# Reordering the weight-load and modulation schedule around attention, projection and routing

## What was changed

Attention: the first layer-1 ada unit is multiplied late in the last six steps, the second one after the loop instead of within it; and in these steps the output projection of a head comes behind the next head's transposes instead of ahead of the product with V. Projection: layer-1 ada units 1, 2 and 3 are multiplied between the projection's halves; the transposes of tile 0 move ahead of the last half, in both layers. Routing: unit 4 is multiplied ahead of the position sums, unit 5 behind the table products. Loads: units 0 to 5 all pass through one place, each load behind the product before it; experts 0 and 1 are loaded during attention, expert 2 after the projections, expert 3 after unit 5. GpSimd's three square roots for heads stand together behind the store of the modulation rows. The part left out below only gives every group of semaphores the same names.

```diff
--- before.py
+++ after.py
@@ -50,16 +50,16 @@
 
 ADA_ORDER = [(0, u) for u in (0, 2, 1, 3, *range(4, ADA_UNITS))] + [(1, u) for u in range(ADA_UNITS)]
 ADA_AT = {unit: n + 1 for n, unit in enumerate(ADA_ORDER)}
-BETWEEN = {1: [(0, 4), (0, 5), (0, 6)], 2: [(0, 7), (0, 8), (0, 9)], 3: [(0, 10), (0, 11)], 4: [(1, 0), (1, 1)]}
-SPOTS = {1: (1, 3, 5), 2: (1, 3, 5), 3: (1, 4), 4: (1, 4)}
-
-
-PLACES = {"Q0": 0, "Q1": 24, "A0": 48, "A1": 64, "A2": 80, "C1": 24, "B0": 0, "B1": 16, "B2": 32}
+BETWEEN = {1: [(0, 4), (0, 5), (0, 6)], 2: [(0, 7), (0, 8), (0, 9)], 3: [(0, 10), (0, 11)], 4: [(1, 0)]}
+SPOTS = {3: (1, 3, 5), 2: (1, 4), 1: (4,)}
+
+
+PLACES = {"Q0": 0, "Q1": 24, "A0": 48, "A1": 64, "A2": 80, "B0": 0, "B1": 16, "B2": 32}
 PLACE = {("qkv", u): f"Q{u % 2}" for u in range(4)}
 PLACE.update({("ada", 0, u): place for u, place in ((0, "A0"), (2, "A1"), (1, "A2"), (3, "A0"))})
 PLACE.update({("ada", 0, u): ("A1", "A2", "A0")[(u - 4) % 3] for u in range(4, ADA_UNITS)})
 PLACE.update({("out", 0, 0): "A0", ("out", 0, 1): "A1"})
-PLACE.update({("ada", 1, u): place for u, place in enumerate(("A2", "C1", "A2", "C1", "A0", "A1"))})
+PLACE.update({("ada", 1, u): "A2" for u in range(6)})
 PLACE.update({("ada", 1, 6): "B0", ("ada", 1, 7): "B1", ("ada", 1, 8): "B2", ("out", 1, 0): "A0", ("out", 1, 1): "A1",
               ("ada", 1, 9): "A2", ("ada", 1, 10): "B0", ("ada", 1, 11): "B1"})
 LANDED, _sum = {}, {}
...
@@ -339,10 +339,10 @@
             if l == 0:
                 at = [(3, 0), (3, 0), (4, 0), (3, 1)][u] if u < 4 else (3, 3)
             else:
-                at = [(4, 0), (4, 0), (1, 1), (1, 2), (1, 3), (7, 0), (2, 0), (7, 0), (3, 0), (2, 0), (7, 0), (2, 0)][u]
+                at = [(4, 0), (1, 1), (1, 2), (1, 3), (7, 0), (6, 0), (2, 0), (7, 0), (3, 0), (2, 0), (7, 0), (2, 0)][u]
             return bank[at[0]][:, P * at[1]:P * at[1] + P]
 
-        ADA_AFTER = {(0, 1): (0, 2), (0, 3): (0, 1), (1, 1): (1, 0), (1, 9): (1, 6), (1, 10): (1, 7), (1, 11): (1, 9)}
+        ADA_AFTER = {(0, 1): (0, 2), (0, 3): (0, 1), (1, 9): (1, 6), (1, 10): (1, 7), (1, 11): (1, 9)}
         ADA_AFTER.update({(0, u): (0, u - 1) for u in range(4, ADA_UNITS)})
 
         def turn_in(part, j):
@@ -419,21 +419,19 @@
                 load("out", 0, half)
             after_ada(0, 11)
             load("ada", 1, 0)
-            sp.wait_ge(qkv_ps, 18)
-            load_expert(0, 0)
-            sp.wait_ge(qkv_ps, 24)
-            load("ada", 1, 1)
-            for u in (2, 3):
-                after_ada(1, u - 2)
+            for e in range(2):
+                sp.wait_ge(qkv_ps, 18 + 6 * e)
+                load_expert(0, e)
+            for u in range(1, 4):
+                after_ada(1, u - 1)
                 load("ada", 1, u)
             sp.wait_ge(proj_ps, 6)
+            load_expert(0, 2)
             for u in (4, 5):
+                after_ada(1, u - 1)
                 load("ada", 1, u)
-            after_ada(1, 3)
-            load_expert(0, 1)
             after_ada(1, 5)
-            for e in (2, 3):
-                load_expert(0, e)
+            load_expert(0, 3)
             for l in range(2):
                 sp.wait_ge(words_done, l + 1)
                 for half in range(2):
@@ -600,11 +598,10 @@
                 spread(mem.lnscale[:, :], l, 4, i, lnscale_in)
                 spread(mem.lnshift, l, 3, i, lnshift_in)
 
-            head_root()
             store_m(0, 4, ADA_UNITS, ADA_AT[0, 11])
             pool.wait_ge(router_ready, 4)
             norm_rows(0, 0)
-            for _ in range(2):
+            for _ in range(3):
                 head_root()
             pool.wait_ge(pv_ps, STEPS)
             for i in range(2):
@@ -808,7 +805,7 @@
                 buf = mem.qkv[w % 2]
                 pe.wait_ge(rope_done, w + 1)
                 pe.wait_ge(qkv_sb, 6 * w + 6)
-                pe.wait_ge(ada_done, (4, 5, 7, 8, 10, 11, 12, 13)[head])
+                pe.wait_ge(ada_done, (4, 5, 7, 8, 10, 11, 12, 12)[head])
                 if head == 7:
                     pe.wait_ge(head_sb, 3)
                 if head >= 1:
@@ -867,7 +864,7 @@
 
             pe.wait_ge(ctx_in, 32)
             for u in range(1, 5):
-                spots = SPOTS[u]
+                spots = SPOTS[len(BETWEEN[u])]
                 for s in range(6):
                     g = 6 * (u - 1) + s
                     if s % 3 == 0:
@@ -881,12 +878,12 @@
                         qkv_group(u, s)
                     if s in spots:
                         ada(*BETWEEN[u][spots.index(s)])
-                    if u == 4 and s >= 1:
-                        project_head(s - 1)
                     if g >= 1:
                         pv(g - 1)
                     if u == 4:
                         turn_head(s)
+                        if s >= 1:
+                            project_head(s - 1)
             pd_transposes(STEPS - 1)
             turn_head(6)
             project_head(5)
@@ -977,30 +974,34 @@
 
             def mixer_to_experts(l):
 
-                project(l, 1, (2, 3))
-                project(l, 2, (6, 7))
+                project(l, 1, (2, 3), (0,))
+                if l == 0:
+                    pe.wait_ge(proj_used, 2)
+                    ada(1, 1)
+                project(l, 1, (2, 3), (1,))
+                project(l, 2, (6, 7), (0,))
                 pe.wait_ge(norm_ready, 6 * l + 4)
-                pe.wait_ge(proj_used, 6 * l + 2)
                 turn(0, (4, 5), strided=True)
                 if l == 0:
                     ada(1, 2)
+                project(l, 2, (6, 7), (1,))
+                if l == 0:
+                    ada(1, 3)
                 pe.wait_ge(norm_ready, 6 * l + 5)
                 wait_turn(pe, TURN_ROUTE[l], 0)
                 turn(1, (4, 5), strided=True)
                 if l == 0:
                     pe.wait_ge(router_ready, 4)
+                pe.wait_ge(proj_used, 6 * l + 2)
                 router(l, 0)
                 wait_turn(pe, TURN_ROUTE[l], 1)
                 router(l, 1)
-                if l == 0:
-                    ada(1, 3)
                 pe.wait_ge(norm_ready, 6 * l + 6)
                 turn(2, (4, 5), strided=True)
                 wait_turn(pe, TURN_ROUTE[l], 2)
                 router(l, 2).then_inc(logits_ps, 1)
                 if l == 0:
                     ada(1, 4)
-                    ada(1, 5)
                     pe.wait_ge(tables_in, 16)
                 pe.wait_ge(msum_done, l + 1)
 
@@ -1024,6 +1025,8 @@
                             last = pe.matmul(dst if rest == 0 else dst.rearrange("p (r n) -> p r n", n=PAIRS),
                                              mem.row_hot[:, c, :], at, start=(c == 0), stop=(c == 2 * TILES - 1))
                     last.then_inc(table_ps, 1)
+                if l == 0:
+                    ada(1, 5)
 
             mixer_to_experts(0)
             mlp(0)
@@ -1646,7 +1649,7 @@
                 link(V.tensor_reduce(mem.words_f[:, :], mem.further.rearrange("p (h n) -> p h n", h=2), AX, ALU.add))
                 V.tensor_copy(mem.words[:, :], mem.words_f[:, :]).then_inc(words_done, 1)
                 if l == 0:
-                    for u in range(2, 6):
+                    for u in range(1, 6):
                         ada_add(1, u)
 
             def gt_evict(S, n, b):
```

More of the change, by code:

```diff
@@ L298, in build, with moe_sems @@
         dve_chain, act_chain, pool_chain = sem("dve_chain"), sem("act_chain"), sem("pool_chain")
-        def moe_sems(tag, fetches):
-            names = ("sidx", "gidx", *fetches, "gt_ps", "gt_act", "gt_dve", "u_ps", "sil", "act", "at_ps", "at_sb", "d_ps",
+        def moe_sems(tag):
+            names = ("sidx", "gidx", "gathered0", "gathered1", "gathered2", "gt_ps", "gt_act", "gt_dve", "u_ps", "sil", "act", "at_ps", "at_sb", "d_ps",
                      "o_act", "o_dve", "scattered", "o_free")
             return {n: sem(f"{n}_{tag}") for n in names}
-        main = [moe_sems(f"main{l}", ("gathered0", "gathered1")) for l in range(2)]
-        extra = moe_sems("extra", ("gathered2",))
+        main = [moe_sems(f"main{l}") for l in range(2)]
+        extra = moe_sems("extra")
         def passes(eng, l, S, first, body):
```

## The computation

```python
for i in range(DEPTH):                                   # DEPTH = 2
    sh_a, sc_a, g_a, sh_f, sc_f, g_f = _ada(c, w_ada[i], b_ada[i])     # silu(c) @ w_ada + b_ada, 6 x 1024
    h = _modulate(x, sh_a, sc_a)
    out = attention(h) @ w_o  if i == 0 else  fourier(h) @ w_out
    x = _post_norm(x, g_a * out, ln_gain[i, 0], ln_bias[i, 0])
    h = _modulate(x, sh_f, sc_f)
    moe = _hier_moe(h, ...)      # best of 4 groups, then best 2 of its 8 experts, 1024 -> 256 -> 1024
    x = _post_norm(x, g_f * moe, ln_gain[i, 1], ln_bias[i, 1])
```

## The kernel as it stood

| what | value |
|---|---|
| time, median of 3 | 1053.05 us (1052.24 to 1054.9) |
| profiled execution: its own time, its span | 1053.05 us, 1051.2 us |
| TensorE matmul busy | 832.2 us (79%) |
| VectorE / ScalarE / GpSimd busy | 329.7 / 166.2 / 159.0 us |
| moved by DMA | 318.11 MB, mean 303 GB/s |
| chain that ended last | PE 48%, DMA 35%, DVE 8%, issue 4% |
| in that chain: DMA of expert weights (up) / of ada weights | 24% / 6% |

### One profiled run, no edit

How to read it: one execution, slowest core, us unless ns; L and a number is a source line. 1 busy time by engine, 2 the same in 40 slices (tenths; PEclk the granted TensorE clock), 3 DMA queues, 4 the chain that set the end, 5 groups by cost and what they waited for, 6 DMA issues and landing times.

```text
span 1051.2 us, 13810 instructions
## 1 busy us (share of the span) xinstructions
PE 832.2 (79%) x4921; PEld 438.8 (42%) x4922; DVE 329.7 (31%) x803; ACT 166.2 (16%) x354; POOL 159.0 (15%) x245
## 2 busy tenths in 40 slices
PE   3899999988976889787778937997599878797740
PEld 2556565655473333333323325664433323232310
DVE  3013555555852111111111147347411110111117
ACT  1122222242001011101111012201101111101110
POOL 1032030311102021111011101001201111111010
PEclk9999999999976999999889977998599998999985
DMA  9993653295397498999999889554569999999831
GB/s 337 365 361 109 217 175 125 81 360 206 92 398 321 178 370 334 419 420 420 419 420 396 329 301 375 194 207 183 227 273 419 420 421 421 419 413 418 357 132 72
DMA packets 90242, 318.11 MB, mean 303 GB/s; under 512 B 13150, under 2 KB 26174, under 8 KB 65624
## 3 DMA queue, kind: packets, MB, share of 16 engines
q1 hardware_dynamic: 70016, 274.60, 66.1%
q0 software_dynamic: 13376, 22.16, 6.1%
q10 hardware_dynamic: 6808, 20.79, 5.2%
HBM read 315.82 MB, written 26.80 MB: 326 GB/s over the span
## 4 chain that ended last, share of the span: by engine, by line
PE 48%; DMA 35%; DVE 8%; issue 4%; ACT 2%; SPq 2%; POOL 1%; ACTq 0%; DVEq 0%; POOLq 0%
DMA ring<-in_w_expert_up 24%; PE psum L919 16%; PE psum L802 8%; PE psum L748 7%; DMA ring<-in_w_ada 6%; PE psum L941 4%; PE psum L697 3%; DMA arena<-h_scratch,gidx 2%; PE psum L906 2%; DMA arena<-y_scratch 1%; PE psum L774 1%; SPq L366 1%; PE psum L1088 1%; PE psum L853 1%; PE psum L831 1%
## 5 line engine op out<-in xcount | busy, mean ns | idle before, releaser
L919 PE MATMUL psum<-ring,arena 128*64 128x512 f32 x1088 | 268.0, 649 | 54.6 <-DMA ring<-in_w_expert_up 50.6
L919 PEld LDWEIGHTS psum<-ring,arena 128*64 128x64 f32 x1088 | 95.0, 149 | 223.8 <-issue 221.7
L941 PE MATMUL psum<-ring,arena 128*64 128x512 f32 x544 | 124.2, 598 | 30.9 <-DVE arena L1663 29.5
L1659 DVE TENSOR_TENSOR arena<-arena,psum 128x256 f32<-128x256 f32 x34 | 14.3, 422 | 311.6 <-ACT arena L1212 311.6
L802 PE MATMUL psum<-ring,hT 128*128 128x384 f32 x288 | 97.9, 494 | 0.0
L941 PEld LDWEIGHTS psum<-ring,arena 128*64 128x64 f32 x544 | 39.7, 136 | 92.0 <-issue 76.6
L578 POOL DMA_INDIRECT y_scratch<-arena,sidx x34 | 34.5, 1014 | 255.3 <-DVE arena L1669 255.3
L748 PE MATMUL psum<-ring,hT 128*128 128x512 f32 x160 | 69.5, 593 | 1.1 <-ACT hT L1285 0.7
L697 PE MATMUL psum<-ring,silu 128*32 128x128 f32 x1536 | 52.7, 296 | 21.5 <-DMA ring<-in_w_ada 21.2
L802 PEld LDWEIGHTS psum<-ring,hT 128*128 128x128 f32 x288 | 54.3, 194 | 34.9 <-issue 1.4
L1669 DVE COPY arena<-psum 128x512 f32<-128x512 f32 x34 | 23.5, 692 | 132.6 <-PE psum L941 132.6
(11 more groups left out here) (177 smaller groups left out, 780.4 us busy)
## 6 DMA issues: line engine op xcount, KB each, us to landing
ring<-in_w_expert_gate SPq DMA_DIRECT2D x64, 1024.0 KB, 12.7
ring<-in_w_expert_up SPq DMA_DIRECT2D x64, 1024.0 KB, 19.5
ring<-in_w_expert_down SPq DMA_DIRECT2D x64, 1024.0 KB, 21.2
ring<-in_w_ada SPq DMA_DIRECT2D x24, 2048.0 KB, 15.7
ring<-in_w_qkv SPq DMA_DIRECT2D x9, 1024.0 KB, 12.4
arena<-m_scratch POOLq DMA_DIRECT2D x12, 512.0 KB, 7.4
h_scratch<-h ACTq DMA_DIRECT2D x6, 1024.0 KB, 10.6
arena<-y_scratch ACTq DMA_DIRECT2D x6, 1024.0 KB, 7.9
```

The lines of the kernel that those rows point to most:

```text
L919: last = pe.matmul(bank[b][64 * e:64 * e + 64, :].rearrange("p (g n) -> p g n", g=2), mem.GT[b][:, c, 64 * e:64 * e + 64], w, start=(c == ...
L941: last = pe.matmul(bank[5 + half][64 * e:64 * e + 64, :], mem.actT[b][:, f, 64 * e:64 * e + 64], w[:, f, 512 * half:512 * half + 512], sta ...
```

## Forecast, written ahead of the run

It took TensorE and VectorE in turn (attention's end, projection), then routing, then layer 0's first gather as limits; attention -3, projection +4, routing -2, gather -5, layer 1 +1 gave -5 us, 1048.0 us, range 1043.0 to 1054.0.

## Measured

Slower: a run takes 0.87% more time than it did.

| | before | after |
|---|---|---|
| time, median | 1053.57 us (4 runs, 1052.24 to 1054.9) | 1063.67 us (4 runs, 1063.31 to 1065.43) |
| ratio after / before | | 1.0087, 95% interval 1.0065 to 1.0109 |
| profiled execution: time, span | 1053.05, 1051.2 us | 1065.38, 1063.6 us |
| TensorE matmul busy | 832.2 us | 835.2 us |
| chain: PE, DMA | 48%, 35% | 50%, 35% |

The forecast was 1048.0 us in a range of 1043.0 to 1054.0; the kernel became slower, by 10.1 us between these medians and by 9.2 us at the ratio of 1.0087. The profiled execution of after is 12.4 us longer than that of before. Of this, 2.1 us arose at 20 us, ahead of everything that was changed: the second ada product started 0.4 us later there and took 3.64 us, against 1.95 us before.

A forecast was written before the change was run, and what follows sets the result against it.

The forecast's parts named there:

- Attention 3 us earlier: Last attention steps: a head's projection, 1.91 us on the chain, moved behind the transposes overlaps the softmax in some steps; 3 us gained.
- Projection 4.9 us longer for TensorE, 4 us for the last norm: Layer 0 projection: two ada products and tile 0's transposes come before the last half ends; VectorE hides about 1 us.
- Routing 2 us earlier without unit 5: Layer 0 routing: without unit 5's product ahead of them, the position sums gain 2 us.
- First gather 5 us shorter: Layer 0's first gather, 8.55 us beside six megabytes of expert loads, has only expert 3 left beside it; 5 us gained.
- Layer 1, 1 us lost to the transposes ahead of the last projection half: Layer 1 projection: its last half waits for the transposes, 1.04 us lost.
- strongest way to a slower kernel: Ada units through one place arrive late; third and fourth hold TensorE some 5 us each before routing: 1058 us; slower 0.10.

## Afterwards

### Why the prediction was wrong

**Main cause of the outcome: a square root on GpSimd that had been put behind a wait for a DMA store.** The change put the store of the modulation rows, and the wait for it to land, ahead of the square root that attention's sixth head needs in its normalisation. In the changed kernel GpSimd idled 6.60 us for the landing and then issued two loads, although the root behind them had its input from 227.18 us on; the root started 4.8 us after its input was done. TensorE stood idle for 6.57 us there, against 1.87 us at the same place in a run with the landing wait put behind the root. The kernel before with this part alone took 1061.85 us against 1052.82 us (ratio 1.0082, interval 1.0053 to 1.0111); the whole change has 1.0087. The changed kernel with the root put back took 1053.94 us against 1052.82 us (1.0005, interval 0.9978 to 1.0031). With the store left in place and only its landing waited for behind the root it came to 1.0028 (1.0007 to 1.0049). The landing wait, with the two load issues behind it, is thus worth 0.6% to 0.8%, 6 to 9 us.

**The step of the prediction that failed** is a term that it put at nothing: its sum counts TensorE, VectorE, the loads and the gather, and has no term for GpSimd, where the change put attention's root behind the wait for the store. That term measured 6 to 9 us, slower. The store's wait could be seen in the trace before: there GpSimd idled 5.92 us for the landing too, but behind the root, where nobody needed it until the next root at 240.38 us. It had only to be asked which instruction the change puts next in that engine's program and who needs it. Two terms that the sum did have failed as well, attention and routing (below), so that the forecast gain was missing even without the root's delay.

**How 4.8 us became more.** TensorE's idle stretch was followed by a stretch at a lower granted clock. Busy time by stage, before and then after (stretch, its length, then busy us and number of instructions of PE, PEld, DVE, ACT, POOL, then granted clock as a share of 2.4 GHz, DMA share, GB/s):

```profile
223.40:229.30 5.90, 5.51 (x80) 3.48 (x80) 3.42 (x14) 1.85 (x7) 2.12 (x3) 1.00 1.02 401
229.30:239.60 10.30, 8.75 (x47) 5.55 (x47) 6.67 (x24) 4.08 (x13) 1.16 (x2) 1.00 1.04 389
```

```profile
225.70:236.30 10.60, 3.70 (x14) 1.66 (x15) 3.41 (x14) 1.83 (x7) 2.07 (x3) 0.81 1.02 420
236.30:246.60 10.30, 9.13 (x39) 6.07 (x40) 5.42 (x18) 3.30 (x9) 0.00 (x0) 0.70 0.23 90
```

The step with the wait has 3.70 us of products in 10.60 us, and its clock and that of the next 10.3 us fell to means of 0.81 and 0.70, between the levels of 2.4 and 1.2 GHz; before it was 1.00 throughout, and so it was in the same two stretches of the kernel with the landing wait off the root (223.25 to 239.30 us), where the step has 3.73 us of products in 5.95 us. Against the kernel with the landing wait off the root, the changed one is 7.1 us late at the projection's start once the 2.4 us that it was late already are taken off (269.87 - 260.32 - 2.44), of which the wait is 4.7 (231.97 - 224.82 - 2.44); the other 2.4 us arise behind the wait, from the scores on, where the clock is lower. By the first expert products the 7.1 us are 9.0 us (344.42 - 333.03 - 2.44). The Trainium skill, "TensorE: Matmul & The Clock Gate", section "What's actually happening", says that a monitor sets the clock by how busy the array has been recently, with the throttled state as the default. The trace agrees: 1.65 us for four products that took 0.92 us before the gap.

The store itself was issued at 222.93 us and had landed at 230.50 us, 7.6 us later, with the 16 DMA engines full in that stretch (a share of 1.01), expert weights among it. The Trainium skill, "DMA: Bandwidth & Descriptors", section "Anatomy of one DMA — SWDGE (gpsimd) path", puts the fixed cost of a DMA at about 2.0 us and most of it into the confirmation that the last byte has landed. Here the way from issue to landing took nearly four times that, and the measurement decides; no run separates the time spent behind the weight loads from the confirmation.

**The other steps**, read from the kernel with only the landing wait taken off the root, against before:

- *Attention 3 us earlier, since a head's projection would overlap the softmax.* Wrong: scores to projection took 260.32 - 223.25 = 37.1 us against 35.9 us, although one ada product of 1.95 us had left this stretch; and with attention's order alone changed the kernel took 1053.68 us against 1052.82 us (1.0013, interval 0.9992 to 1.0035). Where it stood, ahead of the product with V, the head's projection had itself covered a wait: in two steps TensorE now waits 0.57 us there for ScalarE's copy. The last head's projection ran slower on top, 3.68 us against 1.98 us.
- *Projection 4.9 us longer for TensorE, 4 us for the last norm.* Right: 32.7 us against 27.6 us, and in the changed kernel the last norm came 312.17 - 269.87 = 42.3 us after the projection's start, before 297.53 - 259.27 = 38.3 us.
- *Routing 2 us earlier without unit 5.* Wrong: from the last norm to the position sums it is 16.3 us, before 14.1 us. Unit 4 took the place of unit 5. Its load starts only behind the product of unit 3 and beside the load of expert 2, lands 15.7 us later, and TensorE waits 4.21 us for it; the sums start 1.6 us after the mask that they need, before 2.0 us. The mask itself comes 14.6 us after the last norm, before 12.2 us: TensorE, held up 4.05 us for unit 3, takes up the last tile 1.4 us after its norm has ended, and the tile's transposes and routing products take 1.95 and 3.60 us against 1.16 and 3.19 us. This is the serial loading that the prediction named as its strongest way to a slower kernel. In the changed kernel it held TensorE for 4.04 and 4.25 us, where the prediction said some 5 us each. With the root and the old loads both put back the wait for unit 4 was gone and the sums came 2.6 us earlier, yet the kernel took 1053.36 us, against 1053.94 us with the root alone put back, which the intervals do not tell apart: a small part, not the cause.
- *First gather 5 us shorter.* Nearly right: 8.55 us before, 4.46 us here, 4.1 us gained.
- *Layer 1, 1 us lost to the transposes ahead of the last projection half.* Right: projection to the last norm's start 737.51 - 705.62 = 31.9 us in the changed kernel, 725.51 - 694.51 = 31.0 us before.

Not forecast: the first expert products took 9.42 us before, where TensorE had been idle for 8.3 us ahead of the gathered rows, and 7.09 us here, where it had been idle for 1.2 us, as the gather was shorter and unit 5's product stands in it. The granted clock over these products was 0.75 before and 1.00 here. TensorE's wait before (us in total, times, longest), and the two rows of the chain before:

```profile
PE psum L906 <- DMA arena<-h_scratch,gidx: 8.3, 1, 8.3
```

```profile
330.69 9.42 PE psum L919 x32
...
348.25 7.10 PE psum L919 x32
```

In place of the -3, +4, -2 and -5 us of the prediction's sum, attention, projection, routing and gather came to +1.2, +4.0, +2.2 and -4.1 us. So this kernel is 6.1 us behind at the projection's end, 7.2 us at the position sums, 2.3 us at the first expert products, and level at the second (348.24 against 348.25 us). The gain in the gather and in the clock behind it pays for the longer projection and routing and leaves nothing; the forecast gain of 5 us would not have come without the root's delay either: with the root put back the kernel took 1.0005 of the time before, with only the landing wait taken off it 1.0028.

Open: why the versions without the landing wait differ by 0.2% in time (intervals that overlap), and how far the expert phase would pass on an earlier start, as no run reached one that lasted.

### What to carry to other kernels

When a diff reorders lines of an engine that looks idle, read its program as a queue: for each wait, ask which instruction stands behind it and which engine needs that one, however short it is; here a 0.9 us root behind a store's landing cost 6 to 9 us. Issue a store early if it helps, but put the wait for its landing behind work that others need. And before counting a moved product as hidden, look whether it was itself hiding a wait where it stood.

### What the runs showed of the hardware

Two ways in which the clock made an event dearer or cheaper than its own length: after TensorE had stood idle for 6.57 us, four score products took 1.65 us in place of 0.92 us, and the mean granted clock of the next 10.3 us was 0.70. The other way round, with the gather 4.1 us shorter and an ada product of 2.79 us standing in it, TensorE was idle for 1.2 us instead of 8.3 us ahead of the gathered rows, and the 32 expert products behind them ran in 7.09 us in place of 9.42 us, at a granted clock of 1.00 in place of 0.75. No run separates the shorter gather from the product that stands in it.
